# A weight load issued behind the cached values, and the gate's PSUM bank as third bank for the turns of the latent branch

**Profile.** The page is one execution under the profiler, slowest core; times in us unless marked ns, Lnnn a source line. Parts: engine busy times, 40 slices in busy tenths (PEclk is TensorE's granted clock), DMA queues, the critical chain, the costliest instruction groups (busy, mean ns, idle before and its releaser), DMA issues.

```text
span 2172.0 us, 36960 instructions
## 1 busy us (share of the span) xinstructions
PE 2112.5 (97%) x13616; PEld 1885.2 (87%) x13616; DVE 1393.2 (64%) x2833; ACT 970.5 (45%) x2088; POOL 395.4 (18%) x287
## 2 busy tenths in 40 slices
PE   9999989999999999999999999899999999999999
PEld 8998767887989989989899887687889799899897
DVE  4567875645839838838445678666458498397493
ACT  4246765555525314314232467565563353243241
POOL 1120020200004314314012200203000142242230
PEclk9999999999999999999999999999999999999999
DMA  6233224223332222222232332241423222222122
GB/s 215 82 106 120 83 67 124 70 92 125 117 107 75 81 78 78 88 78 88 77 135 75 109 122 79 75 135 53 140 77 136 78 78 88 80 86 88 69 97 78
DMA packets 90681, 207.83 MB, mean 96 GB/s; under 512 B 20676, under 2 KB 46920, under 8 KB 90184
## 3 DMA queue, kind: packets, MB, share of 16 engines
q1 hardware_dynamic: 90504, 205.48, 27.5%
HBM read 181.50 MB, written 23.95 MB: 95 GB/s over the span
## 4 chain that ended last, share of the span: by engine, by line
PE 88%; DVE 4%; ACT 3%; issue 2%; DVEq 1%; POOL 1%; DMA 1%; SPq 0%; ACTq 0%
PE ps L861 28%; PE ps L901 15%; PE ps L1371 8%; PE ps L1373 8%; PE ps L1372 8%; PE ps L913 6%; PE ps L1069 2%; PE ps L1086 2%; PE ps L1013 1%; PE ps L968 1%; PE ps L987 1%; POOL rsq L1903 1%; DVEq L1951 1%; PE ps L1180 1%; PE ps L1351 1%
## 5 line engine op out<-in xcount | busy, mean ns | idle before, releaser
L1432 ACT ACTIVATE w_hi<-raw 128x1024 fp32r<-128x1024 f32 (+4 forms) x172 | 171.0, 997 | 399.1 <-PE ps L861 369.3
L1958 DVE TENSOR_TENSOR w_lo<-raw,w_hi 128x1024 fp32r<-128x1024 f32 (+4 forms) x124 | 139.1, 1123 | 190.1 <-ACT w_hi L1432 186.3
L901 PE MATMUL ps<-h_hi,w_hi 128*128 128x320 f32 x768 | 246.8, 321 | 1.4 <-ACT g L1432 1.4
L901 PE MATMUL ps<-h_hi,w_lo 128*128 128x320 f32 x768 | 237.4, 309 | 0.0
L901 PE MATMUL ps<-h_lo,w_hi 128*128 128x320 f32 x768 | 237.3, 309 | 0.0
L1371 PE MATMUL ps<-th_hi,op_hi 128*128 128x320 f32 x640 | 198.6, 310 | 3.6 <-issue 3.6
L1903 POOL TENSOR_TENSOR rsq<-ssq,mhalf 128x12 f32<-128x12 f32 (+3 forms) x56 | 118.0, 2108 | 453.6 <-DVE ssq L2036 391.1
L1373 PE MATMUL ps<-th_hi,op_lo 128*128 128x320 f32 x640 | 198.8, 311 | 0.0
L1372 PE MATMUL ps<-th_lo,op_hi 128*128 128x320 f32 x640 | 198.5, 310 | 0.0
L861 PE MATMUL ps<-w_hi,act_hi 128*128 128x512 f32 x440 | 174.4, 396 | 0.0
L861 PE MATMUL ps<-w_hi,act_lo 128*128 128x512 f32 x440 | 174.4, 396 | 0.0
(11 more groups left out here) (376 smaller groups left out, 5343.1 us busy)
## 6 DMA issues: line engine op xcount, KB each, us to landing
raw<-in_weights SPq DMA_DIRECT2D x212, 512.0 KB, 3.2
gates<-gst SPq DMA_DIRECT2D x72, 160.0 KB, 1.8
g<-gates SPq DMA_DIRECT2D x12, 960.0 KB, 6.9
raw<-in_weights SPq DMA_DIRECT2D x24, 384.0 KB, 2.9
ktb<-in_cache_fox_kt SPq DMA_DIRECT2D x16, 384.0 KB, 4.5
vc<-in_cache_fox_v SPq DMA_DIRECT2D x16, 384.0 KB, 4.0
x_sb<-in_x_prompt SPq DMA_DIRECT2D x8, 512.0 KB, 5.1
out_y_prompt<-x_sb SPq DMA_DIRECT2D x8, 512.0 KB, 3.3
```

What stands on the lines that cost most here:

```text
L901: mm = pe.matmul(ps[:, 5, 0:HALF], w[:, kk * P:(kk + 1) * P], h_pair[x][:, kk, half * HALF:(half + 1) * HALF], start=kk == 0 and n == 0, s ...
L1432: return act.activation(dst, src, ACT.Copy, scale=scale)
L1958: dve.tensor_tensor(low[:, 0:width], raw[raw_slot(c)][:, 0:width], high[:, 0:width].bitcast(F32), ALU.subtract).then_inc(lo_made.sem, 1)
```

**Timings so far.**

- median of 3 runs: 2170.64 us (2170.27 to 2173.43)
- the profiled execution: 2173.79 us, of which the span from first to last instruction is 2172.0 us
- PE busy: 2112.5 us, 97% of the span
- weight loads (PEld), DVE, ACT, POOL busy: 87%, 64%, 45%, 18%
- mean granted TensorE clock: 0.995 of full speed
- DMA queues' share of 16 engines: 27.5%
- the chain of work that ended last: PE 88%, DVE 4%, ACT 3%, issue 2%

**Computes.**

```python
ya = fox_attention(...)     # branch A: 6 heads, cached keys and values fox_k, fox_v
yb = dsa_attention(...)     # branch B
qc = (_rms(cqa) @ mla_wqb)  # branch C, latent: queries from a low rank,
kv = CKV @ mla_wkvb         # keys and values from the compressed latent
q_nope, q_pe, k_nope = _rms(...), _rope(_rms(...)), _rms(...)
yc = mla_attention(q_nope, q_pe, k_nope, KPE, mv)
g = sigmoid(h @ w_gate)     # three gates, one for each branch
x = x + (ga * ya @ w_fox_out + gb * yb @ w_dsa_out + gc * yc @ w_mla_out) @ w_o
x = x + swiglu(rmsnorm(x))
```

**Modification.** Two things are changed. The weight chunk behind gate half 19 is no longer issued in step 30 but in step 33, behind the loads of the cached values. And the third job of every `mla_turn` goes to bank 5, the gate's; the other jobs go on alternating between banks 6 and 7, as if the third jobs weren't there. `PRIOR` holds for each job the job that had its bank before. The third job waits until the last gate half that PE has begun was moved out, and the next gate half waits until the third job was moved out.

```diff
+THIRD = [JOB["mla_turn", _t] + 2 for _t in range(TT)]
+BANK, PRIOR, _used = [], [], {}
+for _j in range(JOBS):
+    BANK.append(5 if _j in THIRD else 6 + (_j - sum(_k < _j for _k in THIRD)) % 2)
+    PRIOR.append(_used.get(BANK[_j], -1))
+    _used[BANK[_j]] = _j
...
-                        if half:
+                        if half and step != I_FOXS + 6:
                             chunk(C_GATE + 4 + m, m % 2)
+                    if step == I_FOXS + 9:
+                        chunk(C_GATE + 4 + GATES_IN[I_FOXS + 5][0] // 2, GATES_IN[I_FOXS + 5][0] // 2 % 2)
...
+                gates_begun, beside_gates = [0], []
+
                 def gate_half(k, first=0, end=KD):
...
+                    if beside_gates:
+                        pe.wait_ge(tp_out.sem, tp_out.at(L, beside_gates[-1] + 1))
+                        beside_gates.clear()
+                    gates_begun[0] = k + 1
...
                 def bank_of(j):

-                    if j >= 2:
-                        pe.wait_ge(tp_out.sem, tp_out.at(L, j - 1))
-                    return 6 + j % 2
+                    if PRIOR[j] >= 0:
+                        pe.wait_ge(tp_out.sem, tp_out.at(L, PRIOR[j] + 1))
+                    if j in THIRD:
+                        pe.wait_ge(g_moved.sem, g_moved.at(L, gates_begun[0]))
+                        beside_gates.append(j)
+                    return BANK[j]
...
-                    make(ps[:, 6 + j % 2, :]).then_inc(tp_out.sem, 1)
+                    make(ps[:, BANK[j], :]).then_inc(tp_out.sem, 1)
```

**Effect.** New time over old: 0.9928, so faster.

The changed kernel takes 2154.62 us in the median of 4 runs (2154.18 to 2159.36), the kernel before 2170.97 in the same session. The ratio is 0.9928, with a 95% interval of 0.9912 to 0.9943: 16.35 us faster. The forecast was 2152.4 with a range of 2148 to 2160. The profiled execution took 2154.74 us, its span is 2152.9 us, 19.1 less than the span before.

The account below looks back on a forecast made before the run. PE was taken as the bound, busy 2112.5 of 2172.0 us. Turns 7.6, loads 6.5 and clock 4.1 sum to 18.2 us off 2173.79, giving 2155.6; less 3.15 for the median, 2152.4 (chance 0.60), range 2148 to 2160.

Parts of the forecast that it names:

- the first rival: Clock behind the value-load waits: it still falls in one or both layers, giving back 1.7 to 4.1 us; 2156, chance 0.22.
- named signs of being wrong: In the trace: `vc` waits of 2 us or more, clock 0.50 behind them, or idle over 0.5 us before d or expansion.
- The turns: Query transposes on PE, tiles 0 to 4: the third bank removes waits for ACT's moves, 3.8 us per layer, 7.6 in all.
- The rival on the bank: PE's turns: the third bank only moves the wait for ACT to job d or the expansion; 2160, chance 0.07.
- The load: Stream 5's cached values: issued 1.4 us earlier, landing sooner without the chunk ahead; 6.5 us gained over both layers.
- I take 3.5: Stream 5's load: assumed flight of 3.5 us from issue to landing, range 3.3 to 4.4, leaving a 0.7 us wait.
- the third rival: Value loads bound by DMA engines: 4.4 us each, waits 1.6 and 1.3, clock falling as today; 2160, chance 0.05.
- Stream 6's wait: PE's value products for stream 6: a new wait of 0.4 to 0.5 us, hidden today by the long one.
- The clock: PE's stretches behind the long waits: the lower clock no longer occurs, 2.45 and 1.7 us, 4.1 in all.
- From the profile to the median: Whole kernel: the predicted profiled time 2155.6 was lowered by 3.15 us, as the median shown lay below the profile, to 2152.4.
- What was excluded: After the streams: gain given back by another engine (2169, chance 0.04), or the chunk landing late (2189, chance 0.02).

Follow-up runs that it names:

- e3_vc2_later: The changed kernel with stream 7's load of cached values (`vc2`) issued behind stream 6's, in step 33 ahead of the chunk: 2153.34 us.
- e1_chunk_only: The kernel before with only the weight chunk moved behind the loads of cached values, the banks as before: 2163.72 us.
- e6_gate_only: The changed kernel with gate half 20 moved from the end of step 33 to the end of step 31: 2151.18 us.
- e5_gate_in_gap: The changed kernel with `vc2`'s load behind stream 6's and gate half 20 moved from the end of step 33 to that of step 31: 2152.21 us.
- e7_changed_again: The changed kernel itself, unaltered, measured and profiled once more: 2157.75 us beside 2172.25 for the kernel before.

**Why the prediction was right, and which terms were off.**

The direction, the mechanism and the range held; the forecast was 2.2 us too low. By the profile the terms come to 8.5 + 4.5 + 2.6 = 15.6 where 18.2 were forecast: one came out 0.9 too small, two 3.5 too large, and part of the closeness is that these go against each other. The measured 2154.62 lies nearer to the first rival's 2156, the clock falling behind the shorter waits, than to the forecast; and one of the named signs of being wrong, a clock of 0.50 behind the waits, came in layer 0. By the prediction's own steps:

**The turns: right, a little small.** 7.6 forecast, 8.5 in the trace. Each sign that was named is there: c without idle, the expansion 1.74 us after the turn's start (1.8 forecast), the move of a as what d waits for. Most of the rest lies in the turns of tiles 0 to 2, which give 1.02 to 1.03 us each instead of 0.9: the hand-over after b's move was estimated at 0.1 to 0.2 us, and in the turn of tile 2 the expansion starts 0.06 behind that move (ACT's moves of a and b end at 300.94). Tiles 3 and 4 give 0.45 and 0.75, as forecast (0.4 and 0.7).

**The rival on the bank fell.** PE doesn't run into ACT's moves: of 4.6 us of waits 1.4 are left. The Trainium skill (TensorE: Matmul & The Clock Gate, HAM oscillation — how this bites in real kernels) tells of a matmul kernel to which PSUM double-buffering gave no further gain. That did not carry over to this kernel: the bank gave 8.5 us in the trace, and the run with the bank alone is 6.0 us faster.

**The load: right in its order, wrong in its flight.** The step that failed is "I take 3.5" for the flight of stream 5's load. It was 4.3 us, near the end of the range that was given (4.4), and the wait left is 1.55 and 1.37 instead of 0.7. The row of 3.3 us that it leaned on the earlier trace rows was a load with nothing ahead of it, while the row of 4.0 was one behind another; the load in question has `vc2` 1.05 us ahead, and `e3_vc2_later` shows that this neighbour costs it 1.2 us in layer 0 and 0.5 in layer 1. The term was 6.5 and measured 4.5, more than half-way to the 3 of the third rival, whose waits of 1.6 and 1.3 for loads that take 4.4 behind another came for stream 5, and in one layer for stream 6. The Trainium skill (DMA: Bandwidth & Descriptors, Anatomy of one DMA — SWDGE (gpsimd) path) gives a DMA on another kind of queue about 2.0 us and its bytes over 436 GB/s, for this load an estimated 2.9. The traces have 3.1 to 3.7 with nothing ahead and 3.9 to 4.8 behind `vc2`, so for this queue the measurement decides, against it.

**Stream 6's wait: wrong in both layers.** 0.4 to 0.5 were forecast, for a flight of 3.6. Layer 0 has none: the load took 3.7, landed at 322.7, and PE came to it only at 324.2, late from the wait and the lower clock ahead of it. Layer 1 has 1.44, since there the load took 5.1. The weight chunk leaves 0.5 us behind this load, and the prediction had it delay no load of values. That isn't sure: with the chunk there the flight is 3.7 to 5.1 in the traces of the changed kernel, of its second run and of `e1_chunk_only`, and 3.7 and 4.0 in `e6_gate_only`, where the chunk leaves 4.6 us behind. No run settles it.

**The clock: the first rival, by half.** All 4.1 us were booked as won, on the strength of waits of 0.7 and 0.5. With 1.4 to 1.55 it fell in layer 0 and not in layer 1: 2.6 won. The mis-sized wait carried over into this term. That it fell in one layer only was luck to some degree: in the second profiled execution it fell in both, behind 1.61 and 1.88 us.

**From the profile to the median.** The 3.15 us by which the median of before lies under its profile were taken off without a cause. A likely cause is now seen: that execution had the clock's fall in both feed-forward gaps, 3.1 us. Whether the other runs of before had fewer falls isn't shown, as they have no trace. 15.6 us off the median 2170.97 give 2155.4, beside 2154.62 measured.

**What was excluded held.** Nothing is given back later: behind the streams PE is busy for 65.41 of the 65.50 us from 326 to 391.5, as in the earlier trace rows. The chunk lands in time, at 319.49 + 4.5 = 324.0, and ACT reads from the `raw` buffers again only at 335.19.

**What to carry to other kernels.**

An in-order queue of DMA issues passes a wait on to every load behind it: put loads that are needed soon ahead of a refill that waits for another engine. Take a transfer's time from a row with the same neighbours in flight, not from one that had the queue to itself. Where a load's flight can't be shortened, move independent products into it: in `e6_gate_only` one moved gate half made a 4.2 us flight free, and left less waiting in the streams (1.7 us in both layers) than reordering the loads did (2.9). Behind a load's wait another may lie hidden: here the one for the value products' single bank.

**What the runs showed of the hardware that was not expected.**

- A load of 384 KB issued 1.05 us behind one of its size took 3.9 to 4.8 us (eight loads of stream 5: the changed kernel, its second run, `e1_chunk_only` and `e6_gate_only`), and 3.1 to 3.7 with nothing just ahead of it (four: `e3_vc2_later` and `e5_gate_in_gap`). On average the one ahead costs it 0.9 us, though the queues' share of the DMA engines is 28% over the span.
- The clock can fall behind a gap of 1.91 us and stay up behind one of 1.92 in the same execution (`e7_changed_again`), and in the changed kernel it fell behind 1.55 in one layer and not behind 1.37 and 1.44 in the other. What decides it between these was not settled.
